# An expert stage in which ScalarE and VectorE take the turned rows of a block ahead of its first weight piece

## The chip, the cores and the metric

The kernel runs on one NeuronCore of a Trainium2 chip. The metric is the device time of one execution in microseconds; for each kernel the median of its runs is given. A traced execution beside it gives spans, idle times and waits.

## The reference

One layer of a hybrid backbone over 512 latent tokens of width 1024, with 256 context tokens: a modulated RMSNorm, one combined input projection, three mixers (neighbourhood attention, a gated short convolution, chunked gated linear attention), their merge, and then a mixture of 64 experts, of which each token takes 8, beside one shared expert. All is float32. The change touches the routed experts alone:

```
def step(acc, blk):
    tok, w, e = blk
    xb = h_pad[tok]
    hid = jax.nn.silu(xb @ w_gate[e]) * (xb @ w_up[e])
    return acc.at[tok].add((hid @ w_down[e]) * w[:, None]), None
```

w_gate and w_up of an expert are 1024 x 256, w_down is 256 x 1024: 1 MB each.

## The kernel before, in words

Every matrix product runs in three passes (mm3, lines 234 to 236): each operand is split into a rounded "hi" part and a "lo" part, the difference of the value and its hi part, and TensorE adds hi x hi, lo x hi and hi x lo. ScalarE writes the hi parts (activation Copy), VectorE the lo parts (subtract).

The first stages (projection, mixers, merge, router, shared expert) run up to some 1010 us of the span. Then comes the expert stage, then a last one that fetches each token's 8 rows, weighs and adds them and applies the final norm.

**The expert stage.** The tokens of every expert are packed into blocks of up to 128 rows. The router's table tells of each block its expert, whether the expert is new with this block (T_NEW: 0, or 1 plus the place, of three, to which its weights go), and more. This run has 68 blocks and 52 experts with tokens. An expert's weights come in three pieces of 1 MB: piece 0 is one half of the rows of gate and up, piece 1 the other half, piece 2 is down. A block whose expert is not new brings no pieces.

The stage is a software pipeline. Each engine runs its own program, a row of rounds, and in round b it does what belongs to several blocks at once:

- **TensorE**: turn_rows of block b (8 transposes of the gathered rows, line 1935), turn_hidden of block b-2 (2 transposes, line 1945), gate_up of block b-1 in two halves by piece 0 and piece 1 (24 matmuls of 512 columns), down of block b-2 (12 matmuls). down waits for the lo part of the turned Silu rows of the same block (hT_lod), which are turned early in this same round. The next round's turn_hidden waits for the product of block b-1 (mhidd).
- **ScalarE**: hi of piece 0 of block b (hi, line 1802), hi of the turned rows of block b (rows_hi, line 1822, two instructions), hi of the turned Silu rows of block b-2 (hidden_hi, line 1830), hi of piece 1 of block b, the copy of block b-3's result out of PSUM (result, lines 1838 and 1839), Silu of block b-1 (silu, line 1813, waits for gate_up of this round), hi of piece 2 of block b-1.
- **VectorE**: the same chain one step behind: lo of piece 0 (lo, line 1873), rows_lo (line 1891), hidden_lo (line 1898), lo of piece 1, hidden (Silu part times up part, line 1884, writes mhid), lo of piece 2 of block b-1.
- **SyncE** issues the weight loads, each as soon as the piece's place has been used up; **GpSimd** gathers the rows of block b and scatters the results of block b-5.

What sets the order on each engine is the order in which body() calls these functions; the engines meet only through semaphores. The first 6 rounds are written out, the others run in a loop of hardware with two rounds to a turn (u = 0 and u = 1), so every second round begins with a jump back and with reads of the table (look, line 1489). "First round of a pair" is u = 0 in what follows. In rounds of the loop many waits are for a register's value.

Of the kernel before, what the change touches and what calls it, by code (L numbers as in the profile page):

```python
# [118 lines left out]
def build(nc, x, c, ctx, c_ctx, w_mod, b_mod, g_norm1, g_norm2, w_in, na_rpb, w_branch_na, conv_w, w_branch_sc,  # L119
# [24 lines left out]
    with es:  # L144
# [1333 lines left out]
        def block_of(i, u, back, k):  # L1478


            b = i * 2 + (u - back)
            return b, (u - back) % 2, not (isinstance(b, int) and b < 0) and (k is None or back > k)

        def some(n):

            return not isinstance(n, int) or n > 0

        def look(eng, row, b, most):
            return eng.value_load(blktab[0:1, row, DS(b, 1)], min_val=0, max_val=most)

        def sent(i, u, back):

            return i * 16 + ((u - back) // 2) * 16
# [262 lines left out]
        with nc.Block() as block:  # L1756
# [37 lines left out]
            @block.scalar  # L1794
            def _(act):
                def hi(b, new, fills, pc):

                    for place in range(NPL):
                        with act.If(new == place + 1):
                            s = 3 * place + pc  # L1800
                            act.wait_ge(wland[s], fills * (32 if pc < 2 else 16))
                            act.activation(mhi[:, s, :], wraw[:, s], ACT.Copy).then_inc(mhi_done[pc], 1)  # L1802
                    with act.If(new == 0):
                        act.wait_ge(mhi_done[pc], b)
                        act.sem_inc(mhi_done[pc], 1)  # L1805

                def silu(i, u, k):
                    b, par, there = block_of(i, u, 1, k)
                    if there:
                        act.wait_ge(gu_done, b + 1)  # L1810
                        if some(b - 1):
                            act.wait_ge(mhidd, b - 1)
                        act.activation(msg[:, par, :], PS[:, par, 0:FF], ACT.Silu).then_inc(silud, 1)

                def rows_hi(i, u, k):
                    b, par, there = block_of(i, u, 0, k)
                    if there:
                        act.wait_ge(xT_t, b + 1)
                        if some(b - 1):
                            act.wait_ge(gu_done, b - 1)  # L1820
                        for h in range(2):
                            act.activation(xT_hi[:, par, 4 * h:4 * h + 4, :], PS[:, 2 + h, :], ACT.Copy).then_inc(xT_hid, 1)  # L1822

                def hidden_hi(i, u, k):
                    b, par, there = block_of(i, u, 2, k)
                    if there:
                        act.wait_ge(hT_t, b + 1)
                        if some(b - 1):
                            act.wait_ge(dn_done, b - 1)
                        act.activation(hT2_hi[:, par], PS[:, par, 0:2 * P], ACT.Copy).then_inc(hT_hid, 1)  # L1830

                def result(i, u, k):
                    b, par, there = block_of(i, u, 3, k)
                    if there:
                        act.wait_ge(dn_done, b + 1)
                        if some(b - 1):
                            act.wait_ge(y_out[par], sent(i, u, 3))
                        act.activation(ysb[:, par, 0:512], PS[:, 4 + 2 * par, :], ACT.Copy)
                        act.activation(ysb[:, par, 512:], PS[:, 5 + 2 * par, :], ACT.Copy).then_inc(y_a, 1)  # L1839

                last = [None]

                def news(i, u, back, k):
                    b, par, there = block_of(i, u, back, k)
                    return (b, look(act, T_NEW, b, NPL), look(act, T_FILLS, b, NE)) if there else None

                def body(i, u, k):

                    before = last[0] if u and k is None else news(i, u, 1, k)
                    now = last[0] = news(i, u, 0, k)  # L1850
                    if now:
                        if isinstance(now[0], int) and now[0] == 1:
                            act.wait_ge(x1_out, 16)
                        hi(*now, 0)
                    rows_hi(i, u, k)
                    hidden_hi(i, u, k)
                    if now:
                        hi(*now, 1)
                    result(i, u, k)
                    silu(i, u, k)  # L1860
                    if before:
                        hi(*before, 2)
                steps(act, body, 3)

            @block.vector
            def _(dve):
                def lo(b, new, pc):

                    for place in range(NPL):
                        with dve.If(new == place + 1):  # L1870
                            s = 3 * place + pc
                            dve.wait_ge(mhi_done[pc], b + 1)
                            dve.tensor_tensor(mlo[:, s, :], wraw[:, s, :], mhi[:, s, :].bitcast(F), ALU.subtract).then_inc(mlo_done[pc], 1)  # L1873
                    with dve.If(new == 0):
                        dve.wait_ge(mlo_done[pc], b)
                        dve.sem_inc(mlo_done[pc], 1)

                def hidden(i, u, k):
                    b, par, there = block_of(i, u, 1, k)
                    if there:  # L1880
                        dve.wait_ge(silud, b + 1)
                        if some(b - 1):
                            dve.wait_ge(hT_t, b - 1)
                        dve.tensor_tensor(mhid[:, par, :], PS[:, par, FF:], msg[:, par, :], ALU.mult).then_inc(mhidd, 1)

                def rows_lo(i, u, k):
                    b, par, there = block_of(i, u, 0, k)
                    if there:
                        for h in range(2):
                            dve.wait_ge(xT_hid, b * 2 + (h + 1))  # L1890
                            dve.tensor_tensor(xT_lo[:, par, 4 * h:4 * h + 4, :], PS[:, 2 + h, :],  # L1891
                                              xT_hi[:, par, 4 * h:4 * h + 4, :].bitcast(F), ALU.subtract).then_inc(xT_lod, 1)

                def hidden_lo(i, u, k):
                    b, par, there = block_of(i, u, 2, k)
                    if there:
                        dve.wait_ge(hT_hid, b + 1)
                        dve.tensor_tensor(hT2_lo[:, par], PS[:, par, 0:2 * P], hT2_hi[:, par].bitcast(F), ALU.subtract).then_inc(hT_lod, 1)

                last = [None]  # L1900

                def news(i, u, back, k):
                    b, par, there = block_of(i, u, back, k)
                    return (b, look(dve, T_NEW, b, NPL)) if there else None

                def body(i, u, k):
                    before = last[0] if u and k is None else news(i, u, 1, k)
                    now = last[0] = news(i, u, 0, k)
                    if now:
                        lo(*now, 0)  # L1910
                    rows_lo(i, u, k)
                    hidden_lo(i, u, k)
                    if now:
                        lo(*now, 1)
                    hidden(i, u, k)
                    if before:
                        lo(*before, 2)
                steps(dve, body, 3)
                for t in range(TT):
                    vb = vpos[:, t:t + 1, :].to_broadcast([P, TOPK, NE])  # L1920
                    dch(dve, dve.tensor_tensor(eqk[:, :, :], vb, d1[:, t, :, None].to_broadcast([P, TOPK, NE]), ALU.is_equal))
                    dch(dve, dve.tensor_tensor(eqk[:, :, :], eqk[:, :, :], gw[:, t:t + 1, :].to_broadcast([P, TOPK, NE]), ALU.mult))
                    dve.tensor_reduce(wk[:, t, :], eqk[:, :, :], AX.X, ALU.add).then_inc(wk_done, 1)
                    dve.wait_ge(wk_done, t + 1)
# [225 lines left out]
```

## Time and profile before

| | us |
|---|---|
| median of 3 runs | 1759.24 |
| lowest, highest | 1757.55, 1760.77 |
| the profiled execution's own time | 1755.08 |
| span of its trace | 1753.1 |

The table is read so: the runs give the level, and the profiled execution lies 4.2 us under their median. What is reckoned from its trace is taken off its own time and carried over to the median by the same difference. 2.0 us of its time lie outside the span.

The trace shows 29266 instructions. Within the span TensorE's matmuls are busy for 90%, VectorE for 56%, ScalarE for 46%. The expert stage takes some 660 us of the span. In the views, PE is TensorE's matmul track and PEld its weight loads, DVE is VectorE, ACT is ScalarE, POOL is GpSimd, SP is SyncE. A busy PE track hides short stops, as the ends of matmuls are modelled; the start of a weight load is the sharper mark.

### The profile page before, as it was taken

How to read it: one execution, taken by the hardware profiler on the slowest of the kernel's cores; microseconds unless marked ns; L12 is line 12 of the kernel's file. 1: busy time of each engine (PE TensorE's matmuls, PEld its weight loads, DVE VectorE, ACT ScalarE, POOL GpSimd, SP SyncE). 2: the span in 40 equal slices, each digit the busy share in tenths (PEclk: the TensorE clock that was granted, in tenths of full speed). 3: DMA queues.
4: the chain of work that ended last, by engine and by line, in shares of the span. 5: the costliest groups of instructions: out<-in, count | busy, mean ns of one | idle time of the engine just before them, and what ended most of it. 6: DMA issues, size and time to landing. Idle time of an engine off the chain costs nothing. (4 is left out here: it accounts for less than half of the span.)

```text
span 1753.1 us, 29266 instructions
## 1 busy us (share of the span) xinstructions
PE 1572.6 (90%) x7478; PEld 1257.2 (72%) x7479; DVE 979.2 (56%) x1260; ACT 801.7 (46%) x1056; POOL 342.1 (20%) x312
## 2 busy tenths in 40 slices
PE   4898999967998979999996879999999999999946
PEld 2787888833776768888875768887887878888732
DVE  2526832223564552332436766688676688767738
ACT  3415721144454412222212156677676688667701
POOL 1000000000000000000000124455454445444420
PEclk9898999967998989999997989999999999999969
DMA  9212021225124222333421377698798799878557
GB/s 353 80 54 78 11 77 61 83 78 165 58 73 143 77 71 73 96 97 106 170 97 57 134 280 255 228 363 321 266 336 305 264 373 362 289 263 300 201 195 319
DMA packets 114795, 316.13 MB, mean 180 GB/s; under 512 B 34158, under 2 KB 36462, under 8 KB 106024
## 3 DMA queue, kind: packets, MB, share of 16 engines
q1 hardware_dynamic: 94872, 281.01, 45.3%
q0 software_dynamic: 19856, 34.26, 5.4%
q8 instruction: 38, 0.62, 0.2%
q14 instruction: 29, 0.24, 0.0%
HBM read 309.93 MB, written 43.37 MB: 202 GB/s over the span
## 5 line engine op out<-in xcount | busy, mean ns | idle before, releaser
L1873 DVE TENSOR_TENSOR mlo<-wraw,mhi 128x2048 fp32r<-128x2048 f32 x156 | 354.7, 2287 | 105.8 <-ACT mhi L1802 105.6
L1802 ACT ACTIVATE mhi<-wraw 128x2048 fp32r<-128x2048 f32 x156 | 298.5, 1927 | 80.8 <-issue 79.3
L229 DVE TENSOR_TENSOR wlo<-raw,whi 128x2048 fp32r<-128x2048 f32 x51 | 116.5, 2291 | 269.4 <-ACT whi L221 269.2
L221 ACT ACTIVATE whi<-raw 128x2048 fp32r<-128x2048 f32 x51 | 97.2, 1912 | 321.2 <-PE PS L236 298.2
L234 PE MATMUL PS<-mhi,xT_hi 128*128 x544 | 220.2, 405 | 0.0
L236 PE MATMUL PS<-mlo,xT_hi 128*128 x544 | 213.8, 393 | 0.0
L235 PE MATMUL PS<-mhi,xT_lo 128*128 x544 | 212.7, 391 | 0.0
L234 PE MATMUL PS<-hT_hi,whi 128*128 128x512 f32 x416 | 166.0, 399 | 22.1 <-PEq L839 7.7
L235 PE MATMUL PS<-hT_hi,wlo 128*128 128x512 f32 x416 | 165.0, 397 | 0.0
L236 PE MATMUL PS<-hT_lo,whi 128*128 128x512 f32 x416 | 164.4, 395 | 0.0
L1783 POOL DMA_INDIRECT y_dram<-ysb,slotcur x68 | 124.5, 1831 | 139.9 <-ACT ysb L1839 134.0
L234 PE MATMUL PS<-mhi,hT_hi 128*128 x272 | 108.3, 398 | 14.1 <-ACT ysb L1839 12.9
L236 PEld LDWEIGHTS PS<-mlo,xT_hi 128*128 128x128 f32 x544 | 102.8, 189 | 23.0
L235 PEld LDWEIGHTS PS<-mhi,xT_lo 128*128 128x128 f32 x544 | 103.3, 190 | 19.9
L234 PEld LDWEIGHTS PS<-mhi,xT_hi 128*128 128x128 f32 x544 | 103.6, 190 | 19.0
L1538 POOL DMA_INDIRECT xg<-h_dram,idxcur x68 | 102.6, 1509 | 64.2 <-POOL idxcur L1535 59.5
L1129 POOL TENSOR_TENSOR small<-small 128x16 f32<-128x16 f32 x1 | 2.9, 2902 | 551.0 <-DVE small L1156 551.0
L234 PEld LDWEIGHTS PS<-hT_hi,whi 128*128 128x128 f32 x416 | 80.1, 192 | 41.4 <-issue 9.6
L236 PE MATMUL PS<-mlo,hT_hi 128*128 x272 | 106.5, 392 | 0.0
L235 PE MATMUL PS<-mhi,hT_lo 128*128 x272 | 106.0, 390 | 0.0
L1891 DVE TENSOR_TENSOR xT_lo<-PS,xT_hi 128x512 fp32r<-128x512 f32 x136 | 87.2, 683 | 25.5 <-ACT xT_hi L1822 21.5
L1822 ACT ACTIVATE xT_hi<-PS 128x512 fp32r<-128x512 f32 x136 | 73.1, 590 | 48.0 <-ACTq L1805 34.1
(360 smaller groups left out, 2919.7 us busy)
## 6 DMA issues: line engine op xcount, KB each, us to landing
wraw<-in_w_exp_gate_dram SPq DMA_DIRECT2D x104, 512.0 KB, 5.6
wraw<-in_w_exp_up_dram SPq DMA_DIRECT2D x104, 512.0 KB, 7.2
wraw<-in_w_exp_down_dram SPq DMA_DIRECT2D x52, 1024.0 KB, 7.9
raw<-in_w_in_dram SPq DMA_DIRECT2D x36, 1024.0 KB, 5.4
wmr<-in_w_mod_dram SPq DMA_DIRECT2D x32, 512.0 KB, 4.2
yb<-y_dram SPq DMA_DIRECT2D x8, 2048.0 KB, 22.8
wm<-in_w_mod_dram SPq DMA_DIRECT2D x8, 1024.0 KB, 12.2
raw<-in_w_branch_gla_dram SPq DMA_DIRECT2D x4, 1024.0 KB, 4.9
```

The lines of the kernel that those rows point to most:

```text
L221: act.activation(whi[:, i % NSPLIT], raw[:, i % NRAW], ACT.Copy).then_inc(hi_done, 1)
L229: dve.tensor_tensor(wlo[:, i % NSPLIT], raw[:, i % NRAW], whi[:, i % NSPLIT].bitcast(F), ALU.subtract)\
L234: pe.matmul(o, ahi, bhi, start=start, stop=False)
L235: pe.matmul(o, alo, bhi, start=False, stop=False)
L236: return pe.matmul(o, ahi, blo, start=False, stop=stop)
L1129: pool.tensor_tensor(rstd[:, 0:16], ssum[:, 0:16], mhalf[:, 0:16], ALU.pow).then_inc(opow, 1)
L1538: pool.indirect_dma_start(xg[:, par, :], None, h2_dram, bass.IndirectOffsetOnAxis(ap=idxcur[:, par:par + 1], axis=0), bounds_check=SEQ - 1 ...
L1783: pool.indirect_dma_start(y_dram, bass.IndirectOffsetOnAxis(ap=slotcur[:, par:par + 1], axis=0), ysb[:, par, :], None, bounds_check=SEQ * ...
L1802: act.activation(mhi[:, s, :], wraw[:, s], ACT.Copy).then_inc(mhi_done[pc], 1)
L1822: act.activation(xT_hi[:, par, 4 * h:4 * h + 4, :], PS[:, 2 + h, :], ACT.Copy).then_inc(xT_hid, 1)
L1873: dve.tensor_tensor(mlo[:, s, :], wraw[:, s, :], mhi[:, s, :].bitcast(F), ALU.subtract).then_inc(mlo_done[pc], 1)
L1891: dve.tensor_tensor(xT_lo[:, par, 4 * h:4 * h + 4, :], PS[:, 2 + h, :], xT_hi[:, par, 4 * h:4 * h + 4, :].bitcast(F), ALU.subtract).then_i ...
```

## The change

In body() of ScalarE the calls rows_hi and hidden_hi are moved ahead of hi(*now, 0), and in body() of VectorE rows_lo and hidden_lo ahead of lo(*now, 0). Pieces 0 and 1 thus follow each other directly. TensorE, SyncE and GpSimd keep their programs.

```
@@ ScalarE: body(i, u, k)
                     before = last[0] if u and k is None else news(i, u, 1, k)
                     now = last[0] = news(i, u, 0, k)
+                    rows_hi(i, u, k)
+                    hidden_hi(i, u, k)
                     if now:
                         if isinstance(now[0], int) and now[0] == 1:
                             act.wait_ge(x1_out, 16)
                         hi(*now, 0)
-                    rows_hi(i, u, k)
-                    hidden_hi(i, u, k)
-                    if now:
                         hi(*now, 1)
                     result(i, u, k)
                     silu(i, u, k)
@@ VectorE: body(i, u, k)
                     before = last[0] if u and k is None else news(i, u, 1, k)
                     now = last[0] = news(i, u, 0, k)
-                    if now:
-                        lo(*now, 0)
                     rows_lo(i, u, k)
                     hidden_lo(i, u, k)
                     if now:
+                        lo(*now, 0)
                         lo(*now, 1)
                     hidden(i, u, k)
                     if before:
```

ScalarE, first round of a pair in the loop. Before, the end of piece 0 (three places, one of which is taken) and what follows:

```order
L1802 ACTIVATE mhi<-wraw 128x2048 [waits expert_landed6]
L1799 UNCONDITIONAL_BRANCH
L1803 COMPARE_AND_BRANCH
L1803 UNCONDITIONAL_BRANCH [waits ex_hi0]
L1818 REGISTER_ALU
L1820 REGISTER_ALU [waits ex_xT]
L1822 ACTIVATE xT_hi<-PS 128x512 [waits ex_gate_up]
L1829 REGISTER_ALU [waits ex_hidT]
L1830 ACTIVATE hT_hi<-PS 128x256 [waits sc_hi]
L1799 COMPARE_AND_BRANCH
```

And now, from the last read of the table on (ex_xT and ex_hidT tell that rows and Silu rows have been turned; expert_landed that a piece is there):

```order
L1489 TENSOR_LOAD blktab
L1489 ISA x2
L1818 REGISTER_ALU
L1820 REGISTER_ALU [waits ex_xT]
L1822 ACTIVATE xT_hi<-PS 128x512 [waits ex_gate_up]
L1829 REGISTER_ALU [waits ex_hidT]
L1830 ACTIVATE hT_hi<-PS 128x256 [waits sc_hi]
L1799 COMPARE_AND_BRANCH
L1801 REGISTER_ALU
L1802 ACTIVATE mhi<-wraw 128x2048 [waits expert_landed0]
```

The 128x2048 copy of piece 0, with its wait for the landing, stood between the reads of the table and the turned rows, and now stands behind the turned Silu rows.

VectorE, the same place. Before:

```order
L1873 TENSOR_TENSOR mlo<-wraw,mhi 128x2048 [waits ex_hi0]
L1870 UNCONDITIONAL_BRANCH
L1874 COMPARE_AND_BRANCH
L1874 UNCONDITIONAL_BRANCH [waits ex_lo0]
L1890 ISA
L1891 TENSOR_TENSOR xT_lo<-PS,xT_hi 128x512 [waits ex_xT_hi]
L1890 REGISTER_ALU
L1897 REGISTER_ALU
L1898 TENSOR_TENSOR hT_lo<-PS,hT_hi 128x256 [waits ex_hidT_hi]
L1870 COMPARE_AND_BRANCH
```

And now:

```order
L1489 TENSOR_LOAD blktab
L1489 ISA x2
L1889 ISA
L1890 TENSOR_TENSOR xT_lo<-PS,xT_hi 128x512 [waits ex_xT_hi]
L1889 REGISTER_ALU
L1896 REGISTER_ALU
L1897 TENSOR_TENSOR hT_lo<-PS,hT_hi 128x256 [waits ex_hidT_hi]
L1869 COMPARE_AND_BRANCH
L1871 REGISTER_ALU
L1872 TENSOR_TENSOR mlo<-wraw,mhi 128x2048 [waits ex_hi0]
```

hT_lo, for which down waits, had the 128x2048 subtraction of piece 0 ahead of it and now has it behind it; mhid has two such subtractions directly ahead of it now.

## Rows read from the trace of the kernel before

**Rows 1.** Windows, round 3 to round 67: us, busy us by engine, clock, DMA share, GB/s.
```profile
1037.48:1655.70 618.22, 604.73 (x2946) 501.85 (x2945) 455.89 (x406) 442.41 (x533) 301.83 (x254) 1.00 0.83 299
```
**Rows 2.** Timeline of PEld: start us, length us, operation, [idle before <-releaser].
```profile
1037.48 1.08 PEld L1935 LDWEIGHTS PS<-ident,xg 128*128 128x128 f32 x8
...
1200.66 1.08 PEld L1935 LDWEIGHTS PS<-ident,xg 128*128 128x128 f32 x8
...
1208.51 0.19 PEld L234 LDWEIGHTS PS<-mhi,hT_hi 128*128 128x128 f32 x1 [1.29 <-issue]
...
1211.14 1.08 PEld L1935 LDWEIGHTS PS<-ident,xg 128*128 128x128 f32 x8
...
1217.75 0.19 PEld L234 LDWEIGHTS PS<-mhi,hT_hi 128*128 128x128 f32 x1
...
1220.47 1.08 PEld L1935 LDWEIGHTS PS<-ident,xg 128*128 128x128 f32 x8
1221.47 0.32 PEld L1945 LDWEIGHTS PS<-ident,mhid 128*128 128x128 f32 x2
...
1655.70 1.08 PEld L1935 LDWEIGHTS PS<-ident,xg 128*128 128x128 f32 x8
```
**Rows 3.** Waits of TensorE, 1037.48 to 1655.70: total us, times, longest.
```profile
PEld PS L234 <- issue: 21.5, 21, 1.6
...
PE PS L234 <- ACT ysb L1839: 12.9, 20, 1.2
...
PEld PS L1935 <- issue: 4.0, 11, 0.6
```
**Rows 4.** Timeline of ACT, the round that TensorE begins at 1200.66.
```profile
1202.48 1.92 ACT L1802 ACTIVATE mhi<-wraw 128x2048 fp32r<-128x2048 f32 x1 [1.88 <-issue]
...
1205.25 0.39 ACT L1830 ACTIVATE hT_hi<-PS 128x256 fp32r<-128x256 f32 x1
...
1208.27 0.41 ACT L1813 ACTIVATE msg<-PS 128x256 f32<-128x256 f32 x1
1208.54 3.75 ACT L1802 ACTIVATE mhi<-wraw 128x2048 fp32r<-128x2048 f32 x2
```
**Rows 5.** Timeline of DVE, the same round.
```profile
1204.43 2.29 DVE L1873 TENSOR_TENSOR mlo<-wraw,mhi 128x2048 fp32r<-128x2048 f32 x1 [1.51 <-ACT mhi L1802]
1206.64 1.28 DVE L1891 TENSOR_TENSOR xT_lo<-PS,xT_hi 128x512 fp32r<-128x512 f32 x2
1207.84 0.42 DVE L1898 TENSOR_TENSOR hT_lo<-PS,hT_hi 128x256 fp32r<-128x256 f32 x1
...
1210.37 0.42 DVE L1884 TENSOR_TENSOR mhid<-PS,msg 128x256 f32<-128x256 f32 x1
```
**Rows 6.** Timeline, the second round of a pair that begins at 1365.36.
```profile
1365.36 1.08 PEld L1935 LDWEIGHTS PS<-ident,xg 128*128 128x128 f32 x8
...
1371.30 0.41 DVE L1898 TENSOR_TENSOR hT_lo<-PS,hT_hi 128x256 fp32r<-128x256 f32 x1
...
1375.22 0.97 PEld L1935 LDWEIGHTS PS<-ident,xg 128*128 128x128 f32 x8 [0.56 <-issue]
```
**Rows 7.** Timeline, the stage's first two rounds.
```profile
1014.46 1.91 ACT L1802 ACTIVATE mhi<-wraw 128x2048 fp32r<-128x2048 f32 x1 [23.36 <-issue]
...
1020.03 1.95 PE L1935 MATMUL PS<-ident,xg 128*128 128x128 f32 x8 [7.09 <-DVE xT_lo L1891]
```
**Rows 8.** Timeline of SP: the issue of piece 0 of the block turned at 1211.14.
```profile
1196.16 0.34 SPq L1507 DMA_DIRECT2D wraw<-in_w_exp_gate_dram  x1
```
**Rows 9.** Tile wraw, 1100 to 1640: all weight loads.
```profile
DMA to landing us min/median/max: 3.3/6.6/11.7
```
**Rows 10.** Windows, rounds 42 to 51, the densest stretch of new experts; columns as Rows 1.
```profile
1413.02:1511.42 98.40, 94.63 (x462) 78.34 (x460) 83.27 (x69) 80.92 (x90) 51.69 (x40) 1.00 0.95 353
```
**Rows 11.** Timeline of POOL: one of the slot copies.
```profile
1300.12 2.35 POOL L1778 COPY slotcur<-slotidx 128x1 uint32 x1
```
**Rows 12.** Tile xg, whole span: the gathers.
```profile
DMA to landing us min/median/max: 2.8/6.1/9.1
```

More of the change, by code:

```diff
@@ L1850, in body @@
                     now = last[0] = news(i, u, 0, k)
+                    rows_hi(i, u, k)
+                    hidden_hi(i, u, k)
                     if now:
@@ L1854, in body @@
                         hi(*now, 0)
-                    rows_hi(i, u, k)
-                    hidden_hi(i, u, k)
-                    if now:
                         hi(*now, 1)
@@ L1908, in body @@
                     now = last[0] = news(i, u, 0, k)
-                    if now:
-                        lo(*now, 0)
                     rows_lo(i, u, k)
@@ L1913, in body @@
                     if now:
+                        lo(*now, 0)
                         lo(*now, 1)
```

## The prediction

> **What bounds the kernel now.** I read the windows of the stage first. Between the start of round 3 and of round 67 TensorE is busy for 604.73 of 618.22 us, at a granted clock of 1.00 (2.4 GHz), while VectorE and ScalarE have about a quarter of the time free and the DMA engines are at 0.83 [rows 1]. So TensorE bounds the stage, and a change on other engines can only win what TensorE still loses in waiting. The busy column understates that, since the ends of matmuls are modelled. The sharper measure is the time from one turning of rows to the next. A round without a stop takes 1220.47 - 1211.14 = 9.33 us [rows 2]. 64 such rounds are 597.1 us, and they took 1655.70 - 1037.48 = 618.2 us. **TensorE loses 21.1 us here.** That is 1.2% of the kernel, and it caps what the loop can give.
>
> Where does it lose it? The waits name two places: 21 stops of the weight loads of line 234, 21.5 us in all, and 11 stops of 4.0 us ahead of line 1935 [rows 3]. The first are at `down`: in the round that starts at 1200.66 its first weight load comes at 1208.51 after 1.29 us of idleness, 7.85 us into the round, where the next round has it after 6.61 us [rows 2]. That round takes 10.48 us, 1.15 too many. The waits put the matmuls' part of this down to ScalarE's result copy (ysb) [rows 3], but the copy for which `down` asks was done a round earlier. The wait that ends last is for hT_lo: it runs 1207.84 to 1208.26, and the load follows at 1208.51, 0.25 us later [rows 5, 2].
>
> Why is hT_lo late? Follow it backwards. VectorE did the lo part of piece 0 (1204.43 to 1206.64), then the turned rows, then hT_lo [rows 5]. Piece 0 itself waited for ScalarE's hi part, which started at 1202.48 after 1.88 us of idleness [rows 4]. It waited for nothing that the trace shows and its load had long landed: issued at 1196.16 [rows 8], landed at most 11.7 us after an issue, mostly 6.6 [rows 9]. That idleness is the jump to the loop's start with its four reads of the table. So in the first round of a pair ScalarE starts 1.82 us after TensorE, and then puts a 1.9 us copy that nobody needs in this round ahead of the short ones on which `down` hangs.
>
> The 4.0 us ahead of line 1935 are the same chain in the second round of a pair. There hT_lo starts 5.94 us into the round, too early to stop `down`, yet the next round starts 9.86 us after this one, 3.92 us after hT_lo's start, with a stop of 0.56 us [rows 6]. TensorE's sequencer was held at the wait for hT_lo and had its own jump still ahead. By that distance, hT_lo should start within 9.33 - 3.92 = 5.4 us for the jump to stay hidden.
>
> **The change, part by part.** No instruction is added or removed, so each busy time stays and the SP, GpSimd and TensorE programs are untouched; only the order on two engines moves.
>
> *First round of a pair, turned rows first.* Work it out for the round of 1200.66. ScalarE is ready at 1202.48 and the rows are turned by then. rows_hi takes 0.95 us to the next start (0.95 = 1205.25 - 1202.48 - 1.82, the 1.82 being a hi piece followed by something), hT_hi then ends at 1203.82 [rows 4]. VectorE was idle for 1.51 us before 1204.43 [rows 5], so free from 1202.92: rows 1203.0 to 1204.2, hT_lo 1204.2 to 1204.6 (steps of 1.20 and 0.42 [rows 5]). `down` can start undisturbed at 1200.66 + 6.61 = 1207.27, so hT_lo has 2.4 us to spare where it was 1 us late. The stop goes whole. Bounds: all of the `down` stops, or, if what takes their place is as late, nothing.
>
> *Second round.* Rows are turned 1.1 us in, rows_hi and hT_hi follow, and VectorE gets to hT_lo about 3.7 us in, after the lo of piece 2 of the round before. That is under 5.4, so these late starts go as well.
>
> *What is pushed back.* Piece 0 goes behind 1.2 us of ScalarE's work, and on VectorE pieces 0 and 1 stand back to back, directly ahead of mhid, for which the next round's turn_hidden waits. In the same round: ScalarE's piece 0 from 1203.7 to 1205.6, piece 1 to 1207.4, result copies, msg at about 1208.3, as before (1208.27 [rows 4]). VectorE's piece 0 starts at 1205.7, piece 1 ends at 1210.1 (2.21 us each, 1204.43 to 1206.64), mhid ends at 1210.55; it ended at 1210.79 before [rows 5]. Without its stop TensorE starts the next round at 1209.99, and wants mhid 1.00 us later (1220.47 to 1221.47 [rows 2]), at 1210.99. **Margin 0.4 us**: this is what is late next, and it is thin. In the second round mhid ends some 9.4 us in, against 10.3. The weights themselves have time: piece 0 of a block is used by TensorE a round later, 10.6 us in, and is split 7 us in.
>
> *The stage's start.* ScalarE's first act was piece 0 at 1014.46, and TensorE's second turning of rows waited until 1020.03 for xT_lo [rows 7]. With the rows first it starts some 3 us earlier, but gate_up of block 0 then waits for both pieces, which come up to 1.9 us earlier (one piece), and two rounds on mhid comes behind two lo pieces. Between 0 and 1.9 I take 1.0.
>
> *Sum*, against the profiled execution (1755.08 us, 4.2 below the median of the runs shown): loop 21.1, start 1.0, left over from the thin margin 1.0 (0 to 8), in all **-21.1 us**. The tail (empty turns of the loop, last scatter, final stage) is untouched. 1755.08 becomes 1734.0, and the median 1759.24 becomes **1738.1 us**.
>
> **The rivals.**
>
> *A. The wait moves to turn_hidden.* The margin of 0.4 us holds for a jump of the usual length; ScalarE's start varies by half a microsecond between rounds. For: both lo pieces now stand ahead of mhid. Against: in the round reckoned above mhid ends even earlier than before. If each of the 52 rounds with a new expert loses 0.25 us there, 13 us of the 21 go back: -8, 1751 us. Half of that is 1745.
>
> *B. The DMA engines become the bound.* In the densest ten rounds they are busy for 0.95 of 98.40 us, that is 93.5 us [rows 10]; at 9.33 a round these would take 93.3. Against: the lead of the loads. Piece 0 of the block turned at 1211.14 was issued at 1196.16 [rows 8] and will be taken some 2.5 us after the turning, at 1213.7, 17.5 us after its issue, against a longest landing of 11.7 [rows 9]. A shortage of 0.2 us in ten rounds does not use up 5.8. If contention does so all the same, dense stretches keep their old pace: some half of the gain, -10, 1749 us.
>
> *C. GpSimd is held off.* Some of its copies of 128 elements take 2.35 us [rows 11], the length of one lo piece. Two back to back could hold it 4.5 us. A gather may be issued as soon as the block two rounds before has been turned, 18.7 us ahead, and lands within 9.1 us [rows 12]: 9.1 + 2.35 + 4.5 leaves 2.7 us. So 0; if it were short by a microsecond in a third of the rounds, -2 instead of -21: 1757 us. The Trainium skill has a rule that speaks for this rival (SBUF — State Buffer, the section on the physically separate sides): a VectorE instruction with two SBUF inputs and a GpSimd one that reads SBUF lock each other out of a shared port pair for their whole length, without sharing. The trace agrees in kind with that 2.35 us; by the rule alone the lo pieces, with both inputs in SBUF, would hold GpSimd longer now than before, since the turned rows, read from PSUM, no longer part them.
>
> *D. Slower.* ScalarE and VectorE lose their run-ahead: each round they now wait for TensorE's turning before they split any weights, and VectorE's chain (rows, hT_lo, two pieces, mhid, piece 2) hangs on TensorE's start. It needs about 8.8 us of every 9.33. If the lo of piece 0 started 1.2 us later than reckoned, in every round with a new expert, mhid would be 0.8 us too late in 52 rounds: 42 lost for 21 gained, +21, 1780 us. It decides from 0.8 us of added lateness on (0.4 us net, 52 times, is 21). Against it speaks that VectorE sat idle for 1.5 us ahead of piece 0 in the round above.
>
> *E. No difference*: the jump's idleness grows by what it no longer hides, and hT_lo stays as late. Against: ScalarE's idleness of 1.88 us stands ahead of piece 0, which had nothing to wait for.
>
> **How the numbers follow.** About 0.2% (3.5 us) can be told from no change. The forecast has 0.70, rival A 0.12, B 0.06, C 0.03, E 0.03, D 0.06. Faster: the forecast, A and B and the better part of C: 0.90. Same 0.04, slower 0.06. The forecast's own range runs from a start gain of 1.9 and nothing left over, -23 and a further microsecond of spread between runs (1735), to 8 left over, -14 (1745). Taking in the milder part of A and B, down to a gain of 10: 1735 to 1749 us.
>
> **What would show each step.** Right: from the first to the last turning of rows some 597 to 600 us for 64 rounds, no stops of line 234 and none ahead of line 1935, hT_lo ending near 4 us in both rounds of a pair, VectorE's first idleness now ahead of piece 0. A shows as stops ahead of line 1945 (its number of before) with mhid as releaser, B as ScalarE idle before a hi piece with the DMA share near 1 through whole rounds, C as stops ahead of the turned rows with a late gather, D as A in all rounds and rounds above 9.7 us. The forecast is wrong if TensorE still loses over 10 us in the 64 rounds, or if it loses none and the time falls by less than 15.

## The result and the profile after

| | before | after |
|---|---|---|
| median, us | 1758.82 (4 runs) | 1732.4 (4 runs) |
| lowest, highest | 1757.55, 1760.77 | 1731.18, 1736.07 |
| profiled execution's own time | 1755.08 | 1733.46 |
| span of its trace | 1753.1 | 1731.6 |

The ratio of the times is 0.9852, with a 95% interval of 0.9834 to 0.9871: the changed kernel is 1.5% faster. The forecast was 1738.1 us in a range of 1735 to 1749, so the median lies 2.6 us under the range's low end. The direction and the mechanism came out as forecast, the number did not. Between the two profiled executions the gain is 21.6 us, between the medians it is 26.4.

The windows of the changed kernel's trace, from the turning of round 3 to that of round 67 (us, busy us by engine as PE, PEld, DVE, ACT, POOL, clock, DMA share, GB/s), and below them rounds 42 to 51, the densest stretch:

```profile
1035.94:1632.85 596.91, 596.91 (x2946) 504.41 (x2945) 460.61 (x405) 439.74 (x533) 255.65 (x253) 1.00 0.86 311
1399.68:1492.95 93.27, 93.27 (x462) 78.83 (x461) 84.74 (x70) 80.33 (x90) 45.42 (x41) 1.00 0.98 374
```

The 64 rounds took 618.22 us before [rows 1] and take 596.91 now: 21.31 us less, and 9.327 us a round. That is the length of an undisturbed round before [rows 2]. TensorE is busy for the whole of the window, so in this stretch there is nothing more to be had from waits. ScalarE's work is the same within 3 us, VectorE's within 5 us. The dense stretch needed 98.40 us before [rows 10] and 93.27 now.

The weight loads of TensorE in round 20, the one that was followed in the forecast (timeline of PEld: start us, length us, operation):

```profile
1194.49 1.08 PEld L1933 LDWEIGHTS PS<-ident,xg 128*128 128x128 f32 x8
...
1201.10 0.19 PEld L234 LDWEIGHTS PS<-mhi,hT_hi 128*128 128x128 f32 x1
...
1203.82 1.08 PEld L1933 LDWEIGHTS PS<-ident,xg 128*128 128x128 f32 x8
1204.82 0.32 PEld L1943 LDWEIGHTS PS<-ident,mhid 128*128 128x128 f32 x2
```

`down` begins 6.61 us into the round with no idleness ahead of it, where it began after 7.85 with 1.29 us of idleness [rows 2], and the next round begins after 9.33 us.

ScalarE in the same round:

```profile
1195.92 1.09 ACT L1822 ACTIVATE xT_hi<-PS 128x512 fp32r<-128x512 f32 x2 [1.43 <-PE PS L1933]
1196.89 0.39 ACT L1830 ACTIVATE hT_hi<-PS 128x256 fp32r<-128x256 f32 x1
1197.16 3.73 ACT L1802 ACTIVATE mhi<-wraw 128x2048 fp32r<-128x2048 f32 x2
...
1201.72 0.41 ACT L1813 ACTIVATE msg<-PS 128x256 f32<-128x256 f32 x1
```

and VectorE:

```profile
1197.15 1.29 DVE L1890 TENSOR_TENSOR xT_lo<-PS,xT_hi 128x512 fp32r<-128x512 f32 x2 [0.33 <-ACT xT_hi L1822]
1198.36 0.42 DVE L1897 TENSOR_TENSOR hT_lo<-PS,hT_hi 128x256 fp32r<-128x256 f32 x1
1199.12 4.49 DVE L1872 TENSOR_TENSOR mlo<-wraw,mhi 128x2048 fp32r<-128x2048 f32 x2 [0.34 <-ACT mhi L1802]
1203.53 0.42 DVE L1883 TENSOR_TENSOR mhid<-PS,msg 128x256 f32<-128x256 f32 x1
```

hT_lo starts 3.87 us into the round, where it started after 7.18 [rows 2, 5]. ScalarE starts 1.43 us in, not 1.82, and what ends its wait is now TensorE's turning, no longer its own jump [rows 4]. So part of the jump lies beside the end of the round before. mhid ends at 1203.95 and is wanted at 1204.82: a margin of 0.87 us, where the forecast had 0.4. Over the whole window the margin is 0.97 to 0.99 us behind second rounds with a new expert, and behind first ones 0.84 to 0.92 us in 17 rounds and 0.54, 0.64 and 0.77 in three.

The waits of the changed kernel in the 64 rounds (total us, times, longest); four of its rows; no row of the list is TensorE's:

```profile
POOL y_dram L1783 <- ACT ysb L1839: 164.6, 54, 4.6
ACT xT_hi L1822 <- PE PS L1933: 112.3, 64, 3.3
...
DVE mlo L1872 <- ACT mhi L1802: 51.7, 63, 1.6
DVE mhid L1883 <- ACT msg L1813: 46.5, 14, 3.9
```

ScalarE waits for the turned rows in every one of the 64 rounds, 1.75 us on average. That is the run-ahead which it gave up, and it costs TensorE nothing, since both engines still end before TensorE asks.

### The profile page after: what moved, and what is told of

Same layout as the page of the kernel before. It is cut to its first block and busy times, and to the rows that moved or that the text cites. A ratio compares the mean times of both kernels' runs of the same rounds, so it can differ in the third digit from the quotient of the medians.

```text
span 1731.6 us, 29263 instructions
## 1 busy us (share of the span) xinstructions
PE 1566.8 (90%) x7478; PEld 1261.2 (73%) x7479; DVE 984.5 (57%) x1260; ACT 798.9 (46%) x1056; POOL 296.8 (17%) x312
## 5 line engine op out<-in xcount | busy, mean ns | idle before, releaser
L1802 ACT ACTIVATE mhi<-wraw 128x2048 fp32r<-128x2048 f32 x156 | 294.8, 1931 | 0.5
L1783 POOL DMA_INDIRECT y_dram<-ysb,slotcur x68 | 107.4, 1579 | 202.0 <-ACT ysb L1839 192.1
L236 PEld LDWEIGHTS PS<-hT_lo,whi 128*128 128x128 f32 x416 | 80.0, 192 | 17.0
```

The source lines that it names most:

```text
L236: return pe.matmul(o, ahi, blo, start=False, stop=stop)
L1783: pool.indirect_dma_start(y_dram, bass.IndirectOffsetOnAxis(ap=slotcur[:, par:par + 1], axis=0), ysb[:, par, :], None, bounds_check=SEQ * ...
```

## The experiments

**The two kernels again.** The forecast was carried from one trace to a median over a difference of 4.2 us. The first question was whether that difference comes from the rounds or from outside them. So the kernel before and the changed one were both run again, unchanged, beside further runs of the kernel before.

> The kernel before, unchanged: a second trace of it. The open point is why its median lies 4 us above its traced execution while the changed kernel's does not lie above its own. Theory 1: the stops of the loop differ from execution to execution (the start of ScalarE's loop turn is not fixed), so the 64 rounds from the start of round 3 to that of round 67 take 618 us in one and up to 623 us in another, while the rest stays within 1 us. Theory 2: the loop takes 618.2 us within 0.5 us every time, and the 2 to 4 us lie ahead of the expert stage (TensorE's clock steps in the first 1000 us) or in the last stage; then this trace shows it there, or it is spread between executions and chips that has nothing to do with the change.

> The changed kernel, unchanged: a second trace and five rounds against the kernel before. Both theories: 64 rounds in 597 us. Theory 1 (the loop of the kernel before varies, this one cannot, TensorE being without a stop) expects the runs of this kernel to spread less than those of the kernel before. Theory 2 (spread outside the loop) expects the same spread for both, and a ratio near 0.987 to 0.988 once more runs are in (21 to 23 us).

The kernel before against itself: 1755.43 us (1749.93 to 1759.58, 10 runs) beside 1756.53 (1751.28 to 1757.9, 13 runs), ratio 1.0002 [0.9988, 1.0016]. The changed one: 1733.22 (1733.02 to 1735.08, 4 runs), ratio 0.9876 [0.9859, 0.9894]. The windows of the 64 rounds, first the kernel before, then the changed one:

```profile
1036.15:1654.22 618.07, 604.17 (x2945) 501.80 (x2944) 455.34 (x406) 442.37 (x533) 303.69 (x254) 1.00 0.82 299
```

```profile
1035.63:1632.53 596.90, 596.90 (x2946) 504.20 (x2944) 460.24 (x405) 439.87 (x533) 258.12 (x253) 1.00 0.85 310
```

The rounds repeat to 0.15 us and 0.01 us, as the second theory has it. The spans of the two traces of a kernel lie only 0.7 and 0.3 us apart, so these traces by themselves don't show where runs come to differ by 10 us; what all ten traces say of it follows below. The spread of the runs does not decide between the theories: 4.9 us over eight runs of the changed kernel, 10.8 over forty of the one before.

**One engine alone.** Only VectorE's body in the new order, then only ScalarE's. The two cuts are against the changed kernel; ScalarE's wait ahead of its first hi piece (x1_out) is left out of them.

```
dve_only, ScalarE: body() as before      act_only, VectorE: body() as before
-                    rows_hi(i, u, k)    +                    if now:
-                    hidden_hi(i, u, k)  +                        lo(*now, 0)
                     if now:                                  rows_lo(i, u, k)
                         hi(*now, 0)                          hidden_lo(i, u, k)
+                    rows_hi(i, u, k)                         if now:
+                    hidden_hi(i, u, k)  -                        lo(*now, 0)
```

> VectorE's body in the new order, ScalarE's in the old. Theory (the stop is VectorE's lo of piece 0 ahead of hT_lo): ScalarE still does piece 0 first, so in the first round of a pair hT_hi ends some 4.9 us in; VectorE then does the rows by 5.5 and hT_lo by 5.9 us, ahead of the 6.6 at which down can start. The stops at down go; mhid comes at about 10.4 us, near the 10.3 at which turn_hidden wants it. 64 rounds in 598 to 606 us, 12 to 21 us less than before. Rival (ScalarE's place of piece 0 is what counts, since hT_hi is late): the stops at down stay at half or more, 64 rounds in 610 us or more.

> ScalarE's body in the new order, VectorE's in the old. Theory: VectorE still does the lo of piece 0 ahead of the rows, and now gets piece 0's hi later, since ScalarE does the rows first: lo of piece 0 from 4.7 to 6.9 us into the round, rows to 8.2, hT_lo to 8.5, so down stops for some 2 us in every round with a new expert, first and second of a pair alike. 52 such rounds: slower than before by 50 to 110 us. Rival (each half of the change brings its half): faster than before by 5 to 12 us.

VectorE alone: 1739.43 us (1736.02 to 1740.61, 4 runs), ratio 0.9904 [0.9883, 0.9925]. The windows of its 64 rounds:

```profile
1038.08:1639.08 601.00, 600.46 (x2946) 506.23 (x2945) 453.55 (x404) 439.80 (x533) 307.92 (x254) 1.00 0.84 308
```

17.2 of the 21.3 us come from VectorE's order alone: hT_lo no longer stands behind piece 0. The other 4.1 are the wait that rival A speaks of. In this order ScalarE still hands over the turned rows late, behind its hi of piece 0, and both lo pieces follow after that. The timeline of a first round that begins at 1198.04, VectorE first:

```profile
1203.45 0.41 DVE L1898 TENSOR_TENSOR hT_lo<-PS,hT_hi 128x256 fp32r<-128x256 f32 x1
1203.78 4.48 DVE L1873 TENSOR_TENSOR mlo<-wraw,mhi 128x2048 fp32r<-128x2048 f32 x2
1208.18 0.41 DVE L1884 TENSOR_TENSOR mhid<-PS,msg 128x256 f32<-128x256 f32 x1
...
1207.37 1.08 PEld L1934 LDWEIGHTS PS<-ident,xg 128*128 128x128 f32 x8
1208.65 0.31 PEld L1944 LDWEIGHTS PS<-ident,mhid 128*128 128x128 f32 x2 [0.20 <-DVE mhid L1884]
```

mhid ends at 1208.59; the turn_hidden of the second round that begins at 1207.37 wanted it at 1208.37, 1.00 us after the round's start, and gets going at 1208.65. The first rounds of this kernel take 9.33 us; all of the 4.1 us stand in the second ones. So rival A's mechanism is real, and it is ScalarE's half of the change that keeps it away.

ScalarE alone: 1861.06 us (1857.31 to 1861.88, 4 runs), ratio 1.0594 [1.0573, 1.0615], nearly 6% slower, at the dear end of what was expected. The windows of its 64 rounds:

```profile
1041.71:1759.95 718.24, 619.41 (x2946) 498.29 (x2945) 455.73 (x406) 439.65 (x533) 177.31 (x255) 1.00 0.73 256
```

The timeline of a second round that begins at 1196.01:

```profile
1200.52 2.29 DVE L1872 TENSOR_TENSOR mlo<-wraw,mhi 128x2048 fp32r<-128x2048 f32 x1 [2.66 <-ACT mhi L1802]
1202.73 1.28 DVE L1890 TENSOR_TENSOR xT_lo<-PS,xT_hi 128x512 fp32r<-128x512 f32 x2
1203.93 0.41 DVE L1897 TENSOR_TENSOR hT_lo<-PS,hT_hi 128x256 fp32r<-128x256 f32 x1
...
1204.59 0.19 PEld L234 LDWEIGHTS PS<-mhi,hT_hi 128*128 128x128 f32 x1 [2.01 <-issue]
```

VectorE idles for 2.66 us ahead of a piece that nobody needs yet: its hi part now comes late, as ScalarE does the turned rows first, and the lo parts of those rows, whose hi parts are there, must wait behind it. `down` comes 8.58 us into the round instead of 6.61. Against rounds without a stop (596.9 us) the 64 rounds are 121.3 us longer, of which the kernel before had 21.3 already. The 20 first rounds with a new expert take 1.9 us more each, some 38 us, as the late `down` has it. The 30 second rounds with a new expert take 2.8 more each, some 85 us. There the distance that the forecast read off rows 6 shows once more: hT_lo starts 7.91 us into these rounds, 3.92 us later is 11.83, and 11.83 us is what the shortest of those in the loop take; what makes the others longer, up to 12.94, was not followed.

The two halves are not additive: +100.0 and -17.2 alone, -21.3 together. VectorE's new order gains with either order of ScalarE. ScalarE's gains only when VectorE, which takes over from it, has it too.

**One round of a pair alone.** The new order in both bodies for u = 0 only, then for u = 1 only. The cut shows ScalarE's body without its wait for x1_out; VectorE's is changed in the same way.

```
+                    moved = u == 0        # second_of_pair: u == 1
+                    if now and not moved:
+                        hi(*now, 0)
                     rows_hi(i, u, k)
                     hidden_hi(i, u, k)
                     if now:
+                        if moved:
                             hi(*now, 0)
```

> The new order in the first round of each pair only (u = 0), on both engines; second rounds keep the old one. Theory: the stops at down in first rounds go (17.5 of the 21.1 us). In a second round VectorE does the lo of piece 0 from 2.5 to 4.7 us, the rows to 5.9, then hT_lo; that is too early to stop down (6.6) but 0.5 us over the 5.4 beyond which the jump to the loop's start shows, so the round after a second round with a new expert still starts late, by 0.3 to 0.6 us each, in 20 to 25 pairs. 64 rounds in 603 to 611 us against 618 before and 597 with both. Rival (the late starts of first rounds are a thing of the jump alone, whatever hT_lo does, or vanish once the stops are gone): 64 rounds in 597 to 599, or 3.7 us less than 618.

> The new order in second rounds only (u = 1). Theory: ScalarE still begins a first round 1.8 us in with piece 0, so the stops at down in first rounds stay (17 to 18 us in all); the late starts behind second rounds (2.9 to 3.7 us in all) go. 64 rounds in 614 to 616 us. Rival (the back-to-back pieces of second rounds upset the first ones): 64 rounds above 618.

First rounds: 1741.04 us (1735.57 to 1741.76, 4 runs), ratio 0.9916 [0.99, 0.9933]. Second rounds: 1755.0 (1752.26 to 1759.37, 10 runs), ratio 0.999 [0.998, 1.0]. The windows of the 64 rounds and the stops of TensorE that are left, of the first kernel (turn_rows is line 1943 in both):

```profile
1031.26:1633.30 602.04, 601.66 (x2946) 502.67 (x2944) 458.12 (x405) 441.84 (x533) 273.03 (x254) 1.00 0.85 308
```

```profile
PEld PS L1943 <- issue: 8.9, 26, 0.6
```

and of the second:

```profile
1039.94:1657.10 617.16, 602.78 (x2946) 503.00 (x2945) 459.42 (x406) 438.37 (x533) 260.28 (x253) 1.00 0.82 299
```

```profile
PEld PS L234 <- issue: 22.7, 20, 1.7
```

The first kernel bears out both distances of the forecast. The stops at `down` are gone. The late starts after second rounds not only stay, there are more of them: 26 instead of 11 [rows 3], where 20 to 25 were expected. The 15 new ones all follow a first round with a new expert. In such a round TensorE had stopped at `down` before, and the second round behind it, in which hT_lo started at most 5.3 us in, was spared; now nothing holds TensorE there, and hT_lo starts 5.7 to 5.8 us in. In the 26 rounds hT_lo starts 5.5 to 6.0 us in, above the 5.4 that the forecast named, and the next turning follows 3.92 to 3.96 us after that start, as in the 11 of before; the starts are 0.13 to 0.64 us late. Neither in this trace nor in that of before does a second round of the loop with hT_lo at 5.3 us or earlier have a late start. Nor do rounds 3 and 5, where it starts at 5.5 to 5.6 us: these rounds are written out and have no jump behind them but the loop's entry. The 602.04 us fell just short of the 603 that was expected at least.

The second kernel is a partial miss. The late starts are gone, but only 1.1 us comes of it (617.16 against 618.22), where 2 to 4 were expected: the first rounds with a new expert now lose more at `down`, 20.2 us against 17.5. The two traces show why, pair by pair. Before, 8 of the 11 late starts had a first round with a new expert behind them. A second round and the first one behind it took 9.88 + 9.66 us then and take 9.33 + 10.23 now; in seven of the eight pairs the sum is the same within 0.04 us, in the eighth 0.11 shorter. So these late starts cost nothing of their own, they took from the stop that came behind them. Only the three ahead of a first round without a new expert cost time, 0.7 us in all.

**A delay ahead of mhid.** The changed kernel with a reduction into scratch on VectorE directly ahead of mhid, in every round that has one, with a new expert or without. It takes one more piece of work out of the margin of 0.87 us: 0.68 us leaves some in most rounds, 1.35 does not.

```
+                    if block_of(i, u, 1, k)[2]:
+                        dve.tensor_reduce(eqk[:, 0, 0:8], vpos[:, 0:1, :].to_broadcast([P, 8, NE]), AX.X, ALU.add)
                     hidden(i, u, k)
```

(pad_long: 18 in the place of 8.)

> The changed kernel with one idle VectorE reduction of 8 x 64 values (about 0.6 us) ahead of mhid in every round that has one; it writes scratch and changes no result. It measures the margin at turn_hidden, which the prediction had at 0.4 us and the trace of the changed kernel has at 0.85 (mhid ends 9.45 us into a first round, and the weight load that waits for it comes at 10.31). Theory with the measured margin: no stop ahead of line 1943, 64 rounds in 597 to 600 us, the rest of a dense stretch being held by VectorE's total (8.8 + 0.6 = 9.4 us a round). If the margin were the predicted 0.4: stops of 0.2 us in some 50 rounds, 64 rounds in 605 us or more.

> The same with a reduction of 18 x 64 values (about 1.25 us). Theory: mhid is now 0.4 us late in every round with a new expert, and where such rounds follow each other VectorE's total (10.0 us) sets the pace: stops ahead of line 1943, 64 rounds in 620 to 635 us, that is, all of the gain is gone with 1.25 us more ahead of mhid. Rival (VectorE has slack enough, as its 1.5 us of idleness before piece 0 suggests): under 605 us.

The short one took 1733.6 us in its one run, the long one 1754.07. Their groups (line, engine, operation, count | busy us, mean ns | idle before; the stretch from 1036 to 1640 us of both) show the added work, their windows the 64 rounds. The short one:

```profile
L1914 DVE TENSOR_REDUCE eqk<-vpos 128x8 f32<-128x512 f32 x65 | 44.2, 681 | 5.0 <-DVEq L1875 4.9
```

```profile
1036.20:1633.42 597.22, 597.22 (x2946) 504.33 (x2944) 495.02 (x468) 439.99 (x533) 288.11 (x253) 1.00 0.86 310
```

VectorE is busy for 495.02 us of the 64 rounds instead of 460.61, 34.4 us more, and they take 0.3 us more. All of that stands in one round, behind the margin of 0.64 us. The long one:

```profile
L1914 DVE TENSOR_REDUCE eqk<-vpos 128x18 f32<-128x1152 f32 x62 | 83.6, 1349 | 4.4 <-DVEq L1875 4.4
```

```profile
1036.82:1652.09 615.27, 610.68 (x2945) 509.85 (x2944) 534.42 (x468) 444.51 (x533) 302.53 (x253) 1.00 0.83 301
```

The timeline of one of its rounds, which begins at 1180.41:

```profile
1181.28 0.42 DVE L1883 TENSOR_TENSOR mhid<-PS,msg 128x256 f32<-128x256 f32 x1
...
1181.82 0.31 PEld L1945 LDWEIGHTS PS<-ident,mhid 128*128 128x128 f32 x2 [0.34 <-issue]
```

turn_hidden comes 1.41 us into this first round instead of 1.00. VectorE's busy time is 39.4 us longer than with the short pad, and that cost 18.1 us. It is the price curve of rival D: nothing up to the margin, then nearly the whole excess. The 20 first rounds with a new expert (margin mostly 0.87) and the 30 second ones (0.99) would give 20 x 0.48 + 30 x 0.36 = 20.4 us; the 64 rounds grew by 18.4. It falls unevenly: first rounds take 9.79 us on average, 0.46 more, second ones 9.44, 0.11 more, presumably as a round that has been lengthened gives VectorE that much more time. With a margin of 0.4 us the short pad would have cost 0.28 us in each of 50 rounds, 14 us; it cost 0.3. So the pads put the margin between 0.68 and 1.35 us, as the timeline has it. The 620 us and more that were expected of the long pad did not come.

## Why the prediction was wrong, and where it was right

**What bounds: right.** TensorE lost 21.1 us in the 64 rounds by the forecast; 21.3 came back, down to the length of the undisturbed round. Rows 3 can't be added up to this: a weight load's idleness is longer than its round grows (1.29 against 1.15 us in the round of 1200.66), so the two kinds of stops come to 25.5 us there. By the lengths of the rounds the first rounds lost 17.5 us and the second ones 3.8.

**Stops at down in first rounds: right.** They are gone, and hT_lo ends 4.3 us into the round where 3.9 was reckoned. first_of_pair, in which they alone are taken out, is 16.2 us shorter in the 64 rounds.

**Late starts of line 1935: right in mechanism.** In the second round that begins at 1203.82 hT_lo starts 3.55 us in (3.7 reckoned), and the next round starts without a stop. That they and the stops at `down` are not two independent terms was not seen: where a stop comes behind a late start the stop takes it in (second_of_pair gains 1.1 us, not 4), and where the stop goes the late start shows (first_of_pair has 8.9 us of late starts instead of 4.0). The sum for both was not touched by that, as both go together.

**Left over from the thin margin, 1.0 (0 to 8): mis-sized, 0.** The step that failed here is "Margin 0.4 us". It kept the 1.82 us between TensorE's and ScalarE's start, which belonged to a ScalarE that came late to its jump. Now it comes there sooner and starts 1.43 us in. Rival A takes its 0.4 from the same place. The two pads measured what margin there is.

**The stage's start, 1.0 (0 to 1.9): within its bounds.** From the stage's first turning of rows to round 3 it was 25.70 us before and is 24.58 now, 1.1 less. In the second pair of traces it is 26.50 and 24.58, 1.9 less, so the term is known no better than to a microsecond. ScalarE's first act is the turned rows, at 1013.57.

**The traced sum: nearly right, in part by luck.** 1734.0 was forecast for the profiled execution, 1733.46 came: 21.3 + 1.1 + 0.4 earlier at the stage's first turning (1011.36 against 1011.78), less 1.4 in the tail (98.8 us from round 67 to the trace's end, 97.4 before), give the span's 21.4 (21.5 between the rounded spans), and outside the span 1.9 us lie instead of 2.0. The microsecond too much that was left for the margin and the 1.4 us of the tail, costed at nothing, offset each other. The tail was between 97.4 and 100.5 us in ten traces; what moves it was not found.

**Carried over to the median: this is the step that put the number out of the range.** The forecast took the profiled execution to lie 4.2 us under the median of three runs, and added the same 4.2 to its result. But that difference is no property of the kernel. The profiled execution of the changed kernel lies 1.1 us above its median, and the one before 3.7 below: 4.8 us of the 26.4 are nothing but this. Over all 40 runs of the kernel before that stood beside these experiments the median is 1756.9 us (1749.9 to 1760.8), over 8 runs of the changed one 1733.2 (1731.2 to 1736.1). That is a gain of 23.6 us; the spans of the two pairs of traces give 21.5 (1753.1 to 1731.6) and 21.1 (1752.4 to 1731.3), near the 21.1 forecast. So the failed term is this one: +4.2 us were added and the runs show -1.1, 5.2 us of the 5.7 by which the median lies under the forecast. The two ratios, 0.9852 and 0.9876, have intervals that share only 0.9859 to 0.9871. The low end of the range had "a further microsecond of spread between runs"; it needed about four, as the lone trace at 1755.08 beside runs of 1757.55 to 1760.77 could have told.

Where does the spread come from? The rounds repeat within 0.2 us. The program ahead of the expert stage does not, though not one instruction of it was touched: the stage's first turning of rows comes between 1006.74 (first_of_pair) and 1013.64 us (act_only) in the ten traces. The windows from 0 to 1000 us of first_of_pair and of act_only:

```profile
0.00:1000.00 1000.00, 886.89 (x4274) 705.49 (x4276) 449.24 (x778) 330.36 (x484) 19.80 (x24) 0.94 0.30 100
```

```profile
0.00:1000.00 1000.00, 884.62 (x4244) 699.36 (x4246) 442.75 (x767) 330.33 (x484) 16.65 (x20) 0.93 0.29 100
```

The one that is further on at 1000 us (4274 matmuls against 4244) had the higher granted clock. Ahead of the stage TensorE is idle for 11% of the time, and part of the time its clock is at 1.2 GHz, the lower of its two levels: 119.5 us in the first trace and 146.8 in the second, summed from the clock records of the same 1000 us. In the 64 rounds the granted clock is 1.00 in all ten traces, also in act_only, where TensorE is busy for only 619.41 of 718.24 us.

The runs without a trace have their mean granted clock on record (1 is 2.4 GHz), but for the first four of the kernel before. Of the other 36 runs of that kernel the eight at 0.950 or more took 1753.2 us on average and the nine at 0.946 or less 1758.0; the fastest, 1749.93 us, had 0.953, the slowest, 1759.78, had 0.945. The changed kernel's eight go the same way, from 1731.2 us at 0.950 to 1736.1 at 0.946. So the level of a run goes with its clock. That the clock is the cause is likely, as the round lengths don't vary, and was not shown by an experiment.

**The rivals.** A did not happen, but its mechanism is what ScalarE's half of the change prevents (dve_only, 4.1 us). B: the DMA engines are now at 0.98 in the dense stretch, near what was reckoned, and TensorE does not stop for them. D: the run-ahead is gone, as it said, but 0.87 to 0.99 us of margin stood in most rounds where it took 0.4. E: the jump's idleness shrank for TensorE instead of growing.

C asked whether GpSimd is held off. Its two largest groups in the changed kernel's trace, 1037 to 1656 us (count | busy us, mean ns | idle before):

```profile
L1783 POOL DMA_INDIRECT y_dram<-ysb,slotcur x66 | 105.2, 1594 | 190.9 <-ACT ysb L1839 181.0 <-POOL slotcur L1778 9.8
L1538 POOL DMA_INDIRECT xg<-h_dram,idxcur x63 | 65.1, 1034 | 59.8 <-POOL idxcur L1535 55.0 <-issue 4.7
```

The same groups before had a mean of 1880 and 1539 ns. GpSimd's busy time in the 64 rounds fell from 301.83 [rows 1] to 255.65 us, though VectorE's two long subtractions stand back to back now. The timelines show what decides. A gather of before and the subtraction in which it begins (the second of two):

```profile
1210.71 4.48 DVE L1873 TENSOR_TENSOR mlo<-wraw,mhi 128x2048 fp32r<-128x2048 f32 x2
1213.99 2.12 POOL L1538 DMA_INDIRECT xg<-h_dram,idxcur  x1 [0.95 <-POOL idxcur L1535]
```

and a gather of the changed kernel, between two subtractions:

```profile
1197.71 1.03 POOL L1538 DMA_INDIRECT xg<-h_dram,idxcur  x1 [0.85 <-POOL idxcur L1535]
```

It holds for all GpSimd instructions in the 64 rounds of all ten traces. A gather takes 1.02 to 1.05 us when no lo subtraction of a weight piece runs at its start (544 of them), and 1.88 to 2.73 us when one does (86); a scatter 0.99 to 1.03 (194) and 1.73 to 2.65 (441). Such a gather or scatter ends 0.9 us after the subtraction, a copy of indices 0.04 us after it. A subtraction that begins during a gather or scatter does not lengthen it; a copy that begins up to 0.04 us ahead of one is held like one that begins in it. Before, 28 of the 63 gathers began in a subtraction, now none does: their place in the round has moved, and that took 32 of the 46 us off. In act_only no gather and no scatter begins in one, and GpSimd is busy for 177.31 us; in dve_only the scatters and copies meet more of it, and it is 307.92.

By the rule of the Trainium skill on the shared port pair (SBUF — State Buffer, the section on the physically separate sides) the forecast had GpSimd held longer than before. The traces agree with the rule, in that what begins during such a subtraction is held until its end, and not with the conclusion: GpSimd's busy time is 46 us shorter, as none of its gathers begins in one any more, and its scatters begin later in one (those that do take 1.77 us on average instead of 2.17). Nor were two subtractions back to back ever seen to hold it for the 4.5 us that were feared; its longest instruction in the 64 rounds of any trace took 2.73 us.

## What to carry to other kernels

When engines work in a chain, change the order on all of them together: VectorE's half of this change was worth -17, ScalarE's +100, and both together -21 us. The half that is dear is the one on the engine that hands over, while the one that takes over still wants the old order. Put first what the bounding engine asks for first, and the bulk work that it needs a round later behind it, but measure how much time is left ahead of the next thing it asks for, since work put there costs nothing until the margin is used up and nearly its whole excess after. Two stops that lie one behind the other are not two terms: take them from the lengths of rounds, not from idle times added up. An engine beside the path can get faster or slower by where its instructions fall, with no change to its program. And a forecast from one trace gives the difference of two traces; before it is carried over to a median, set how much the runs of one kernel differ (here 10.8 us) against the gain.

## What the hardware showed that was not expected

- **A turn of the loop fetches no code.** The loop of hardware had been read as costing ScalarE 1.88 us of idleness per turn [rows 4], and 3.92 us on TensorE from hT_lo's start to the next turning [rows 6]. The DMA queues that carry instructions, in the changed kernel's trace from 1060 to 1620 us, some 30 turns of the loop on each engine (packets, MB, share of 16 engines):

```profile
q1 hardware_dynamic: 33651, 146.70, 71.6%
q0 software_dynamic: 17071, 29.92, 15.1%
q8 instruction: 1, 0.02, 0.0%
q14 instruction: 2, 0.02, 0.0%
```

  Three instruction packets, 0.04 MB, in 30 turns, and the same three in the trace of the kernel before: the jumps do not fetch code anew. The Trainium skill (Runtime: NRT & Kernel Launch, section "Instruction fetch mechanics") says that a taken branch whose target is out of the window held forces a fetch of the target's page. This trace has no such fetches for the loop to pay for, so what a turn costs here lies in the jump itself, the reads of the table and the waits for register values, in shares that no run here took apart.
- **How long a gather takes is set by what VectorE does when it begins.** With no edit to its program the gathers' mean went from 1539 to 1034 ns, by whether a VectorE subtraction with both inputs in SBUF was running when they began, while the copy of the indices ahead of them, which now meets more of one, went from 626 to 755 ns.
- **Landings came later without harm.** In the dense stretch the share of the DMA engines rose from 0.95 to 0.98 and the longest landing of a weight piece from 11.7 us [rows 9] to 13.9, of a gather from 9.1 us [rows 12] to 10.3; the run-ahead of the loads took both.
